# Values of the item three back ahead of the scores of the new item in a dilated attention loop

### Which function is being tuned?

```python
DILATED_PATTERNS = ((128, 1), (512, 4), (2048, 16))     # (window, dilation)
...
def dilated_attention(q, k, v, window, dilation):       # every query block sees its own and the previous key block
    ...
    scores = jnp.einsum('bhrnqd,bhrnkd->bhrnqk', qb, kc, preferred_element_type=jnp.float32)
    ...
    valid = ((dist >= 0) & (dist <= blk))[None] & (blk_idx * blk + ki[None] - blk >= 0)
    scores = jnp.where(valid, scores, NEG_INF)
    m = jnp.max(scores, axis=-1, keepdims=True)
    p = jnp.exp(scores - m)
    denom = jnp.sum(p, axis=-1, keepdims=True)
    out = jnp.einsum('bhrnqk,bhrnkd->bhrnqd', p, vc.astype(jnp.float32)) / denom
    lse = (m + jnp.log(denom))[..., 0]
...
        outs, lses = zip(*[dilated_attention(qh, kh, vh, w, d) for (w, d) in DILATED_PATTERNS])
        wts = jax.nn.softmax(jnp.stack(lses, axis=0), axis=0)
        att = jnp.einsum('pbhs,pbhsd->bhsd', wts, jnp.stack(outs, axis=0))
```

### Which lines change?

In TensorE's loop the values of item t-3 are issued ahead of the scores of item t instead of behind them. The order of the other engines and all waits are as before.

```diff
             for t in range(NI + 7):
+                if 3 <= t < NI + 3:
+                    values(t - 3)
                 if t < NI:
                     scores(t)
                 if t == 14:
                     lru_ss(3, 7)
-                if 3 <= t < NI + 3:
-                    values(t - 3)
                 if t >= 7:
                     att_ss(t - 7)
```

### What does the profiler show before the change?

The page is one execution under the profiler, slowest core; times in us unless marked ns, Lnnn a source line. Parts: engine busy times, 40 slices in busy tenths (PEclk is TensorE's granted clock), DMA queues, the critical chain, the costliest instruction groups (busy, mean ns, idle before and its releaser), DMA issues.

```text
span 527.1 us, 11637 instructions; the slowest of 8 cores (524.3 to 527.1 us)
## 1 busy us (share of the span) xinstructions
PE 408.3 (77%) x4244; PEld 220.2 (42%) x4244; DVE 348.7 (66%) x491; ACT 347.9 (66%) x508; POOL 97.8 (19%) x92
## 2 busy tenths in 40 slices
PE   0025889788597968799898768679999999399993
PEld 0025344333243423344343225556777767034441
DVE  1577657478568788998898447867778786224432
ACT  3202399889788975878769877767878876133331
POOL 1040000000000100000000000232544344136665
PEclk9999999979889997999998786689999999699997
DMA  8999960230200670220700072190000002119996
GB/s 239 338 305 209 208 165 27 71 90 1 81 1 26 134 121 2 80 70 17 196 1 2 0 242 79 20 143 2 4 4 3 4 2 51 73 42 309 279 287 241
DMA packets 15640, 54.95 MB, mean 104 GB/s; under 512 B 1632, under 2 KB 3808, under 8 KB 13920
## 3 DMA queue, kind: packets, MB, share of 16 engines
q1 hardware_dynamic: 12816, 45.81, 28.0%
q0 software_dynamic: 2768, 8.39, 10.1%
HBM read 52.10 MB, written 10.49 MB: 119 GB/s over the span
## 4 chain that ended last, share of the span: by engine, by line
PE 41%; ACT 19%; DVE 17%; issue 12%; DMA 6%; POOL 2%; SPq 2%; DVEq 1%; POOLq 1%; ACTq 0%
PE ps L686 10%; PE ps L651 9%; PE ps L619 6%; DMA big<-w_ada 6%; PE ps L527 5%; PE ps L508 5%; DVE big L1063 3%; PE ps L522 2%; ACT L770 2%; DVE big L1093 2%; ACT big L880 2%; DVE big L1095 2%; ACT big L770 2%; DVE big L1059 2%; ACT big L771 1%
## 5 line engine op out<-in xcount | busy, mean ns | idle before, releaser
L527 PE MATMUL ps<-big 128*128 128x512 bf16 x384 | 91.6, 389 | 9.3 <-DVE big L1095 9.3
L880 ACT ACTIVATE big<-ps 128x1024 bf16<-128x1024 f32 x76 | 75.4, 1018 | 14.2 <-PE ps L619 13.5
L1157 DVE TENSOR_TENSOR big<-big 128x1024 bf16<-128x1024 bf16 x76 | 66.8, 908 | 25.7 <-ACT big L880 24.5
L651 PE MATMUL ps<-big 128*64 128x32 bf16 (+2 forms) x1784 | 73.5, 245 | 1.5 <-issue 1.0
L508 PE MATMUL ps<-big 128*128 128x512 bf16 x256 | 65.2, 411 | 9.8 <-DVE big L1095 5.4
L619 PE MATMUL ps<-big 64*128 64x32 bf16 (+1 forms) x984 | 51.9, 252 | 15.1 <-ACT big L880 10.3
L686 PE MATMUL ps<-big 128*128 128x512 bf16 x256 | 58.0, 387 | 5.8 <-DVE big L1178 4.5
L527 PEld LDWEIGHTS ps<-big 128*128 128x128 bf16 x384 | 37.1, 99 | 54.6 <-issue 16.1
L651 PEld LDWEIGHTS ps<-big 128*64 128x64 bf16 x1784 | 53.0, 124 | 13.2 <-issue 9.7
L426 POOL COPY big<-big 128x3 f32<-128x3 f32 x16 | 3.4, 210 | 246.6 <-DVE big L1041 246.6
L619 PEld LDWEIGHTS ps<-big 64*128 64x128 bf16 x984 | 35.5, 136 | 32.2 <-issue 31.6
(11 more groups left out here) (112 smaller groups left out, 626.9 us busy)
## 6 DMA issues: line engine op xcount, KB each, us to landing
big<-x SPq DMA_DIRECT2D x32, 512.0 KB, 7.1
big<-w_ada SPq DMA_DIRECT2D x8, 1024.0 KB, 18.6
out<-big SPq DMA_DIRECT2D x16, 512.0 KB, 4.6
big<-w_att POOLq DMA_DIRECT2D x4, 1024.0 KB, 14.1
big<-w_ada SPq DMA_DIRECT2D x8, 512.0 KB, 4.3
big<-vscr SPq DMA_DIRECT2D x2, 2048.0 KB, 10.1
big<-w_lru POOLq DMA_DIRECT2D x8, 256.0 KB, 28.0
vscr<-big SPq DMA_DIRECT2D x1, 2048.0 KB, 12.4
```

Source lines behind the costliest of these rows:

```text
L527: ins = pe.matmul(o, lhsT=hT[:, kc, i * 128:(i + 1) * 128], rhs=W_[:, kc, :], start=(kc == 0), stop=(kc == 7))
L651: ins = pe.matmul(of, lhsT=lh, rhs=rh, start=fresh[what, a], stop=False, skip_group_check=True)
L880: act.activation(out=Pt[pt], in_=view(ps[:, sb_ * 512:sb_ * 512 + 1], [[512, 2], [1, 512]]), func=AF.Exp, scale=0.125).then_inc(sem("a_e"), 1)
L1157: dve.tensor_tensor(out=pv, in0=pv, in1=mview, op=ALU.mult).then_inc(sem("v_p"), 1)
```

### How long did it take before?

| what | value |
|---|---|
| median of 3 runs | 535.96 us |
| the profiled execution's own time; its span (slowest core) | 528.65 us; 527.1 us |
| busy over the span: TensorE, VectorE, ScalarE, GpSimd | 408.3, 348.7, 347.9, 97.8 us |
| attention's exponentials (L880) | 76, mean 1018 ns |
| masks (L1157) | 76, mean 908 ns |
| idle of L619 (scores) before it, for L880, whole span | 10.3 us in 5 waits, the longest 4.5 |
| idle of L880 before it, for L619 | 13.5 us |
| the two activations of the reciprocal (L892, L894), 305 to 435 us | 594 and 636 ns |
| TensorE busy in 380 to 395 us, granted clock | 14.74 of 15 us, 1.00 |
| TensorE busy in 320 to 335 us, granted clock | 8.37 of 15 us, 0.61 |
| the kind-2 exponential's end and its mask's start, timeline | 387.51 and 387.62 us |
| starts of the kind-1 scores and of the kind-3 values, timeline | 384.37 and 384.70 us |
| starts of the kind-0 values of two pairs, timeline | 380.73 and 387.97 us (7.24 apart) |

### Did it help?

The edit cost 1.8% of the run time.

The changed kernel is slower: 539.72 us, the median of 20 runs (536.83 to 545.49), beside 529.69 us for the kernel before in 20 runs; the ratio is 1.018 with a 95% interval of 1.0146 to 1.0214, about 9.5 us.

A forecast was written before the change was run, and what follows sets the result against it. TensorE was taken to set the pace in the steady attention, ScalarE to limit at the start. The terms +4 (ordinary pairs), +0.5 (last values) and -1.5 (start) summed to +3 us, giving 538.9 us, range 534.5 to 542.5.

The forecast's parts named there:

- The term for the ordinary pairs: Steady attention: TensorE waits 0.1 to 0.5 us per pair, say 0.3, for the kind-3 mask; about 13 pairs, +4 us.
- the forecast chain: ScalarE from kind-4 values: kind-3 exponential ends at about 5.2 us, mask ready at 6.0 to 6.4, TensorE arrives at 5.9.
- leaving out the chunk ends: Steady attention: the sum counted about 13 pairs at 0.3 us each and had no separate term for chunk ends.
- The gain at the start: First 35 us: values move into TensorE's 4.46 us idle before scores; only part survives as ScalarE limits, -1.5 us.
- The last values: Last kind-4 values, already waiting for their mask, have 0.55 us less work ahead of them: +0.5 us.
- The clock: Opposite outcome: masks just in time, values in the start's idle time raise the clock earlier, 534 us; over 0.2% faster 0.22.

### Why was the prediction right about the direction and too small in size?

**What made the kernel slower.** In the old order the values of an item stood right behind the scores of the item three later, in the new one right behind those of the item two later. That takes one item of slack from every product that ScalarE, VectorE and GpSimd make for TensorE. Behind the first chunk TensorE had waited 0.6 us in all (core 4); with the change it waits 6.0 us, 2.8 for masks and 3.2 for the squares at the three chunk ends. With the reciprocal's two activations cut to 64 of 512 columns in both orders, the cost of the new order in the loop falls from 7.8 to 3.9 us (133.3 to 141.2 us, and 131.1 to 135.0 us), and an ordinary pair takes 7.21 to 7.24 us in either order. That shows the main cause: too little room on ScalarE between the kind-4 values and the kind-3 mask, for the same work as before. It doesn't explain all: at the chunk ends most of the cost stays with that cut (1.9 of 2.5 us), and there the way over VectorE and GpSimd counts, for with GpSimd's gating and squares cut to 64 columns the pairs with a chunk's end take no longer than before. On core 2, whose clock stayed at 1.00, the loop lost 7.0 us: the pairs without a chunk's end 2.9, those with one 3.2, the start 1.0, of which 0.56 is only a group of values counted earlier. The mean of 7.8 us has the clock of five other cores in it.

**The term for the ordinary pairs was right.** The prediction added up ScalarE's chain from the kind-4 values to the kind-3 mask and let TensorE arrive 0.1 to 0.5 us too early in each pair, say 0.3. Measured: the kind-3 values came 0.11 us late, and the kind-4 values waited another 0.23: 0.34 in the pair. That the size fits is in part luck: by the forecast chain with the mask at 0.69 us the kind-3 values alone wait 0.1, and the rest was to come from a mask made longer by GpSimd; that longer mask is there, but on the kind-4 item. The prediction multiplied by 13 pairs and got 4 us; eleven intervals run in this state, and the eight without a chunk's end gave 2.9 us.

**The step that failed was leaving out the chunk ends.** The sum had no term for them. It treated all pairs as alike, although the sum of squares at the end of a chunk waits for GpSimd behind VectorE behind the same reciprocal, which comes later by all that now stands ahead of it. On core 4 the wait was already there before the change at two of the three chunk ends (0.28 and 0.34 us, that is, with no slack at all), and it grew to 1.06 at each of the three. The three pairs with a chunk's end lost 3.2 us on cores 2 and 4 (2.5 on the mean of the eight), as much as the whole forecast. The pair after each lost about 0.4 too, where its kind-2 values now waited 0.56 for a mask behind 2.74 us of VectorE work. With GpSimd's work cut to 64 of 512 columns the sum waits no more and the loop is down to 136.0 us, from 141.2.

**The gain at the start did not come.** The prediction let the values fill the 4.46 us of idle time ahead of the scores and kept 1.5 us of it. The values did move into it, but they waited 3.54 us themselves, for a mask that VectorE made late:

```profile
330.98 1.92 PE L651 MATMUL ps<-big 128*64 128x128 bf16 x16 [3.54 <-DVE big L1157]
...
333.97 1.92 PE L651 MATMUL ps<-big 128*64 128x32 bf16 x64 [0.29 <-DVE big L1157]
335.82 0.64 PE L619 MATMUL ps<-big 64*128 64x128 bf16 x8
336.62 1.02 ACT L880 ACTIVATE big<-ps 128x1024 bf16<-128x1024 f32 x1 [1.25 <-PE ps L619]
```

(core 4 after). But the scores at 335.82 still stand behind 1.92 us of values, ScalarE idles 1.25 us for them where it had idled 0.87 at that place, and in this part ScalarE and VectorE set the pace, with the last groups of the RG-LRU in their programs. TensorE's time was free there; delivering scores later was not. With the new order in the first chunk alone the loop took 134.5 us, 1.2 us over before: nothing was gained up to the kind-4 scores of the fifth pair of heads (47.9 us, before 48.0), and the pair behind it, with the first chunk's end, took 9.75 us in place of 8.50.

**The last values** were forecast to add 0.5 us, because less work stands ahead of them while their mask comes no sooner. That held: TensorE's waits in the last pair grew from 0.28 to 0.88 us on core 4, by 0.6. The way from the last scores to the first output matmul grew by 0.3 us (15.5 to 15.8) although it holds 0.56 us less of values.

**The clock** entered the prediction only as a possible gain. It went the other way: 1.00 on all cores behind the first chunk before, with one or two new drops on five of eight after. On core 4 the pair with the drop took 9.42 us against 7.84 on core 2 at full clock, so one such drop costs about 1.6 us, and the time of the kernel is that of its slowest core.

**The numbers.** The forecast was 538.9 us from 535.96 us, +0.55%; the measured change is +1.8%. That the median of 539.72 us lies close to the forecast is no merit of the sum: the kernel before ran at 529.69 us in the same comparison. About 8.1 of the 9.5 us are found in the stages (7.8 and 0.3), as means of the eight cores. The rest fits the choice of the slowest core: the slowest core's span stood 0.9 us above the mean of the eight before (526.9 and 526.0 us, twelve executions) and 2.1 us above it after (536.1 and 534.0 us, sixteen executions). That the differing clocks make this spread is likely and not shown.

Two repairs that keep all work were tried and are no way out. With the reciprocal ahead of the exponential on ScalarE the ordinary pair stays at 7.54 to 7.58 us, since then the kind-4 scores wait 0.28 us for the kind-2 exponential (ratio 1.023). With VectorE's product ahead of its mask as well the chunk's end gets 0.8 us shorter and the pair behind it 2 us longer (ratio 1.027).

### What carries over to other kernels?

In this loop the pacing engine was 98% busy and nearly free of waits, so issuing a consumer one step earlier had nothing to gain there and only spent slack. Count that slack for every product it consumes, also for the rare ones at the end of a group, which may have none left: here a wait of 0.3 us in the profile was the sign of it. And filling idle time of an engine in a stretch that other engines paced was worth nothing here, since it put work ahead of what those engines waited for.

### What did the runs show of the hardware?

The mask on VectorE (two bf16 inputs in SBUF) takes 0.69 us alone and a mean of 0.95 us with GpSimd's gating and squares beside it (0.69 with these cut to 64 columns). The timeline shows whose turn it is: the mask that starts 0.06 us ahead of GpSimd's multiplication takes its 0.69 us and GpSimd takes 1.65 instead of the 1.15 that it takes where no mask runs (the last pair of core 4); the mask that starts inside that multiplication takes about 1.34. The Trainium skill ("SBUF — State Buffer", section "Who interferes with whom") says that a VectorE instruction with two SBUF inputs contends with a GpSimd instruction that reads SBUF, and that order of issue decides which of them is held up; by that rule, the trace agrees.

TensorE's granted clock fell in a stretch where the engine was idle for no more than 1.06 us at a time: on core 4 behind waits of 0.33, 1.06 and 0.57 us within 9 us, after which 16 matmuls took 1.82 us instead of 1.06. Waits of like size left it at 1.00 on cores 1, 2 and 5, so these waits alone don't tell when it falls.
